# Second layer's first five weight pieces in three passes: where VectorE's low halves go and how the modulation rows are spread

**Profiler page.** The page is one execution under the profiler, slowest core; times in us unless marked ns, Lnnn a source line. Parts: engine busy times, 40 slices in busy tenths (PEclk is TensorE's granted clock), DMA queues, the critical chain, the costliest instruction groups (busy, mean ns, idle before and its releaser), DMA issues.

```text
span 2130.6 us, 24722 instructions
## 1 busy us (share of the span) xinstructions
PE 1992.8 (94%) x9388; PEld 1588.8 (75%) x9388; DVE 1617.9 (76%) x2030; ACT 1118.0 (52%) x1130; POOL 85.4 (4%) x134
## 2 busy tenths in 40 slices
PE   8999899999899997999998998899999777999996
PEld 4677688888647776888878775788888664888885
DVE  1787688899557868988886185889988555898896
ACT  1223376777222334777753372577776341667773
POOL 1111000000111100000000000000000000000000
PEclk9999899999999998999998999899999998999998
DMA  9777678999884854989994501688989411899992
GB/s 381 287 289 293 208 265 331 361 356 359 318 313 170 321 177 184 377 321 356 359 348 156 201 1 40 252 325 322 352 315 360 145 61 50 311 349 342 359 359 116
DMA packets 56414, 574.65 MB, mean 270 GB/s; under 512 B 5856, under 2 KB 9952, under 8 KB 24032
## 3 DMA queue, kind: packets, MB, share of 16 engines
q1 hardware_dynamic: 34704, 500.19, 62.3%
q0 software_dynamic: 15264, 59.78, 7.6%
q10 hardware_dynamic: 6320, 12.97, 1.8%
HBM read 569.77 MB, written 3.15 MB: 269 GB/s over the span
## 4 chain that ended last, share of the span: by engine, by line
PE 70%; issue 18%; DVE 9%; ACT 2%; DMA 1%; POOL 0%; DVEq 0%; ACTq 0%; POOLq 0%; SPq 0%
PE bank L787 68%; DVE ring_parts L1933 2%; PE bank L819 2%; DVE mix L2075 1%; DVE work L1933 1%; DMA consts<-in_cst 1%; DVE mix L1933 1%; ACT work L1463 1%; DVE small L1933 1%; DMA ring<-in_weights 0%; ACT mix L1463 0%; DVE oT L2111 0%; DVE work_parts L1933 0%; DVE mix L2427 0%; ACT xT L1463 0%
## 5 line engine op out<-in xcount | busy, mean ns | idle before, releaser
L1933 DVE TENSOR_TENSOR ring_parts<-ring,hi_ring_parts 128x2048 fp32r<-128x2048 f32 x422 | 947.9, 2284 | 101.9 <-ACT hi_ring_parts L1463 101.1
L1463 ACT ACTIVATE hi_ring_parts<-ring 128x2048 fp32r<-128x2048 f32 x422 | 797.5, 1913 | 268.7 <-PE bank L787 202.1
L787 PE MATMUL bank<-hi_ring_parts,tokens 128*128 128x512 f32 x2048 | 662.8, 393 | 3.0 <-DVE mix L1933 1.7
L787 PEld LDWEIGHTS bank<-hi_ring_parts,tokens 128*128 128x128 f32 x2048 | 384.6, 188 | 84.9 <-DVE mix L1933 3.4
L787 PE MATMUL bank<-ring_parts,tokens 128*128 128x512 f32 x1024 | 399.1, 390 | 0.0
L787 PE MATMUL bank<-hi_ring_parts,work_parts 128*128 128x512 f32 x1024 | 326.4, 390 | 0.0
L1463 ACT ACTIVATE work<-bank 128x512 f32<-128x512 f32 (+6 forms) x207 | 108.8, 527 | 278.6 <-PE bank L787 266.5
L787 PEld LDWEIGHTS bank<-hi_ring_parts,work_parts 128*128 128x128 f32 x1024 | 192.2, 188 | 40.0
L787 PEld LDWEIGHTS bank<-ring_parts,tokens 128*128 128x128 f32 x1024 | 192.6, 188 | 37.6
L787 PE MATMUL bank<-ring_parts,work_parts 128*128 128x512 f32 x512 | 199.3, 389 | 0.0
L787 PE MATMUL bank<-ring,xT 128*128 128x512 f32 (+2 forms) x352 | 138.4, 552 | 1.6 <-DVE xT L2451 1.6
(11 more groups left out here) (230 smaller groups left out, 2253.3 us busy)
## 6 DMA issues: line engine op xcount, KB each, us to landing
ring<-in_weights SPq DMA_DIRECT2D x237, 2048.0 KB, 8.2
hi_ring<-in_ada POOLq DMA_DIRECT2D x38, 512.0 KB, 12.3
mod_rows<-in_ada POOLq DMA_DIRECT2D x25, 512.0 KB, 5.8
work<-in_ada POOLq DMA_DIRECT2D x22, 512.0 KB, 5.9
work<-in_vecs POOLq DMA_DIRECT2D x8, 1024.0 KB, 5.3
mix<-in_ada POOLq DMA_DIRECT2D x11, 512.0 KB, 6.1
work<-bias_rows ACTq DMA_DIRECT2D x4, 1024.0 KB, 8.2
ring<-in_weights SPq DMA_DIRECT2D x2, 1024.0 KB, 8.3
```

What stands on the lines that cost most here:

```text
L787: ins = nc.tensor.matmul(o, lhsT, rhs, start=start, stop=stop)
L1463: return nc.scalar.activation(o, i, f, **kw)
L1933: return v.tensor_tensor(o, a, b, op)
```

**Starting point.**

| what | us |
|---|---|
| three runs, median | 2136.43 |
| lowest and highest | 2132.14, 2138.69 |
| profiled execution, its own time | 2132.45 |
| its span | 2130.6 |
| TensorE busy in the span | 1992.8 (94%) |
| VectorE busy | 1617.9 (76%) |
| ScalarE busy | 1118.0 (52%) |
| POOL busy | 85.4 (4%) |

**Computes.**

```python
for l in range(DEPTH):
    q, k, v, r, a_low, u, v_sgu = split_proj(x @ w_in[l])
    y_gla = gla_group(q, k, v, r, a_low, w_a2[l], b_a[l], gla_norm_g[l])
    y_sgu = sgu_group(u, v_sgu, w_s[l], b_s[l], sgu_ln_g[l], sgu_ln_b[l])
    h = jnp.concatenate([y_gla, y_sgu], axis=-1) @ w_out[l]
    x = layer_norm(DN_ALPHA * x + h, ln_g[l, 0], ln_b[l, 0])
    ...
```

**Modification.** In the second layer the five pieces go in three passes. The transposed input is split into xT (high) and the first half of mix's storage (low). The gate product stays in float32 and is made on the high and on the low half, and stands first. ScalarE rounds qk as soon as the layer before is done, v behind the input's high halves, r behind q, sv behind the gate's logarithm and u behind r's two activations. VectorE makes the low halves of each piece ahead of the rows of that stretch. As `hi_ring` is now in use, the early rows of this layer get five homes in `work` in place of the eight. Of the rows of layer 1, "gate" has 12 in place of 14, in two groups of six, and "query" 12 in place of 10. ScalarE waits for the rows before it writes the memory keys over those homes. Layer 0 is as before.

```diff
@@ -65,10 +65,10 @@
 ADA_COLS = 6 * D // P
 ADA_EACH = 1
 ADA_LOADS = ADA_COLS // ADA_EACH
-ADA_FRONT = 8
+ADA_FRONT = [8, 5]
 ADA_LATE = 5
 ADA_PLAN = [{"key": 2, "gate": 4, "mixed": 2, "out": 4, "query": 8, "xo": 4},
-            {"key": 3, "gate": 7, "mixed": 1, "out": 4, "query": 5, "xo": 4}]
+            {"key": 3, "gate": 6, "mixed": 1, "out": 4, "query": 6, "xo": 4}]
...
@@ -77,6 +77,7 @@
...
+SECOND_LAYER = "qk/ v/ r/ sv/ u/ xk0 xk1 out0/ out1/ xv0 xq0/ xq1/ xv1 xo0/ xo1/".split()
 FIRST_LAYER = "qk v r sv u xk0 xk1 out0/ out1/ xv0 xq0/ xq1/ xv1 xo0/ xo1/".split()
 EVEN_LAYER = "q c/ kw/ mq/ ck cv mk/ mv/ out0 out1".split()
 ODD_LAYER = "c sq/ sk/ up out0 out1".split()
@@ -86,7 +87,7 @@
 
     halves, parts, base = [], {}, {}
     for tag, first in MOE_FIRST.items():
-        linear = {"e": EVEN_LAYER, "o": ODD_LAYER}.get(tag, FIRST_LAYER)
+        linear = {"0": FIRST_LAYER, "1": SECOND_LAYER, "e": EVEN_LAYER, "o": ODD_LAYER}[tag]
         for m, name in enumerate(linear, first - len(linear)):
             if name.endswith("/"):
                 parts[f"{tag}.{name[:-1]}"] = (m, len(halves))
@@ -333,6 +334,7 @@
         gg = cut(oT[:, :, :].rearrange("p a b -> p (a b)"), 0, NT, 256)
         x_parts = [oT_parts[:, :, :], cut(mix_parts[:, :, :].rearrange("p a b -> p (a b)"), 0, DC, S)]
         o_parts, q_parts = [oT_parts[:, :, :], xT_parts[:, :, :]], [xT_parts[:, :, :], oT_parts[:, :, :]]
+        in_parts = [xT_parts[:, :, :], x_parts[1]]
         gE = cut(oT[:, :, :].rearrange("p a b -> p (a b)"), 512, NT, 256)
         gkd = cut(oT[:, :, :].rearrange("p a b -> p (a b)"), 1024, NCHUNK, 256)
         states = cut(xT[:, :, :].rearrange("p a b -> p (a b)"), 0, NCHUNK, 2, 256)
@@ -442,13 +444,16 @@
         nm, den = sm("nm", 2, 2), sm("den", 2, 2)
         decay = sm("decay", 2, NCHUNK)
         alow = sb("alow", S)
-        ada_homes = [hi_plain[:, j // 2, j % 2 * D:(j % 2 + 1) * D] for j in range(ADA_FRONT)] + \
-            [mod_rows[:, 0, :], mod_rows[:, 1, :], cut(work, GL + 2048, D), cut(work, GL + 3584, D), mix[:, 0, :]]
+        ada_homes = [hi_plain[:, j // 2, j % 2 * D:(j % 2 + 1) * D] for j in range(ADA_FRONT[0])] + \
+            [mod_rows[:, 0, :], mod_rows[:, 1, :], cut(work, GL + 2048, D), cut(work, GL + 3584, D), mix[:, 0, :]] + \
+            [cut(work, at, D) for at in (2048, 3072, 4096, 5120, 13312)]
 
         def ada_slot(l, k):
 
             early = ADA_EARLY[l]
-            return k % ADA_FRONT if k < early else ADA_FRONT + (k - early) % ADA_LATE
+            if k < early:
+                return k % ADA_FRONT[l] + (0, ADA_FRONT[0] + ADA_LATE)[l]
+            return ADA_FRONT[0] + (k - early) % ADA_LATE
 
         def ada_full(l, k):
 
@@ -508,7 +513,7 @@
         rstd_ready = sem("rstd_ready")
         dve_steps, act_steps, pool_steps = sem("dve_steps"), sem("act_steps"), sem("pool_steps")
         att_max, att_exp, att_prob = sem("att_max"), sem("att_exp"), sem("att_prob")
-        ada_loaded = [sem(f"ada_loaded{j}") for j in range(ADA_FRONT + ADA_LATE)]
+        ada_loaded = [sem(f"ada_loaded{j}") for j in range(sum(ADA_FRONT) + ADA_LATE)]
         ada_summed = sem("ada_summed")
         c_loaded = sem("c_loaded")
         x_half, x_row = sem("x_half"), sem("x_row")
@@ -1212,21 +1217,33 @@
 
             def first_layer(l):
                 tg = f"{l}"
+
+                def projected(n):
+                    if l == 0:
+                        w = columns(piece())
+                        for T in range(NT):
+                            natural(f"{tg}.{n}.{T}", T, lambda c: w[:, c, :])
+                    else:
+                        w = split_piece(f"{tg}.{n}")
+                        for T in range(NT):
+                            product(f"{tg}.{n}.{T}", [(0, 512, P, moving(w, T, 0, 512, in_parts))])
+
                 if l == 0:
                     queries_and_keys(tg)
                     pe.wait_ge(setup_loaded, 32)
+                wl = pr("w_alow", 2, DC * 16)[:, l, :].rearrange("p (c n) -> p c n", c=DC)
+                if l == 0:
+                    product(f"{tg}.alow", [(0, S, GATE_RANK, [(wl[:, c, :], xT[:, c, :]) for c in range(DC)])])
                 else:
                     for q in range(DC // 2):
                         ready(f"{l - 1}.turn3.{q}")
-                    w = columns(piece())
-                    transposed(f"{tg}.q", [lambda c, m=m: w[:, c, m * P:(m + 1) * P] for m in range(2)])
-                    product(f"{tg}.k", [(T * 256, (T + 1) * 256, P, [(xT[:, c, T * P:(T + 1) * P], w[:, c, 256:512])
-                                                                   for c in range(DC)]) for T in range(NT)])
-                wl = pr("w_alow", 2, DC * 16)[:, l, :].rearrange("p (c n) -> p c n", c=DC)
-                product(f"{tg}.alow", [(0, S, GATE_RANK, [(wl[:, c, :], xT[:, c, :]) for c in range(DC)])])
-                w = columns(piece())
-                for T in range(NT):
-                    natural(f"{tg}.v.{T}", T, lambda c: w[:, c, :])
+                    release[0] += owed[0]
+                    owed[0] = 0
+                    product(f"{tg}.alow", [(0, S, GATE_RANK, [(wl[:, c, :], t[:, c, :].bitcast(F32)) for c in range(DC) for t in in_parts])])
+                    w = split_piece(f"{tg}.qk")
+                    product(f"{tg}.q", [(m * S, (m + 1) * S, P, still(w, m, in_parts)) for m in range(2)])
+                    product(f"{tg}.k", [(T * 256, (T + 1) * 256, P, moving(w, T, 256, 256, in_parts)) for T in range(NT)])
+                projected("v")
 
                 def memory_values(q):
                     w = columns(piece())
@@ -1238,11 +1255,6 @@
                     for j in range(2):
                         transposed(f"{tg}.xk.{2 * q + j}",
                                    [lambda c, m=m: w[:, c, m * P:(m + 1) * P] for m in (2 * j, 2 * j + 1)], src=memT)
-
-                def projected(n):
-                    w = columns(piece())
-                    for T in range(NT):
-                        natural(f"{tg}.{n}.{T}", T, lambda c: w[:, c, :])
 
                 ready(f"{tg}.alow")
                 wa = pr("w_a2", 2, 256)[0:GATE_RANK + 1, l, :]
@@ -1770,22 +1782,35 @@
             for l in range(DEPTH):
                 tg = f"{l}"
                 if l:
-                    turned(f"{l - 1}.turn3")
+                    act.wait_ge(ov_done, 1)
+                    split(f"{tg}.qk")
+                    turned_high(f"{l - 1}.turn3", in_parts[0])
+                    split(f"{tg}.v")
+                    whole(alow[0:GATE_RANK, :], f"{tg}.alow")
                 whole(gqT, f"{tg}.q", scale=0.125)
-                whole(alow[0:GATE_RANK, :], f"{tg}.alow")
+                if l == 0:
+                    whole(alow[0:GATE_RANK, :], f"{tg}.alow")
+                else:
+                    split(f"{tg}.r")
                 for T in range(NT):
                     whole(gv[:, T, :], f"{tg}.v.{T}")
                 act.wait_ge(gla_abs, l + 1)
                 step(fn(gE, gE, ACT.Exp, scale=-1.0))
                 fn(gE, gE, ACT.Ln, bias=1.0).then_inc(gla_log, 1)
+                if l:
+                    split(f"{tg}.sv")
                 for T in range(NT):
                     whole(gr[:, T, :], f"{tg}.r.{T}", ACT.Silu)
+                if l:
+                    split(f"{tg}.u")
                 for T in range(NT):
                     whole(sv[:, T, :], f"{tg}.sv.{T}", ACT.Gelu_apprx_tanh)
                 whole(gE, f"{tg}.rem", ACT.Exp)
                 whole(decay, f"{tg}.dec", ACT.Exp)
                 for T in range(NT):
                     whole(su[:, T, :], f"{tg}.u.{T}", ACT.Gelu_apprx_tanh)
+                if l:
+                    act.wait_ge(ada_summed, ADA_COLS * l + ADA_EARLY[l] - 2 * ADA_PLAN[l]["mixed"])
                 for j in range(4):
                     whole(xkT[:, 2 * j:2 * j + 2, :], f"{tg}.xk.{j}")
                     if j == 0:
@@ -2508,10 +2533,16 @@
             for l in range(DEPTH):
                 tg = f"{l}"
                 if l:
-                    turned(f"{l - 1}.turn3")
+                    turned_low(f"{l - 1}.turn3", *in_parts)
+                    split(f"{tg}.qk")
+                    split(f"{tg}.v")
+                    modulation(l, ADA_PLAN[l]["key"])
                 p_ = bank(f"{tg}.k")
                 drained(f"{tg}.k", v.tensor_copy(gk, p_[:, :].rearrange("p (t n) -> p t n", t=2)))
-                modulation(l, ADA_PLAN[l]["key"])
+                if l:
+                    split(f"{tg}.r")
+                else:
+                    modulation(l, ADA_PLAN[l]["key"])
 
                 p_ = bank(f"{tg}.z")
                 z = p_[:, :].rearrange("p (t n) -> p t n", t=2)
@@ -2521,7 +2552,13 @@
                 tell(gla_abs)
                 dve.wait_ge(gla_log, l + 1)
                 tt(gg, gg, gE, ALU.subtract).then_inc(gla_g, 1)
-                modulation(l, ADA_PLAN[l]["gate"])
+                if l:
+                    split(f"{tg}.sv")
```

(7 more changed lines are left out.)

**Estimate beforehand.** TensorE's unbroken 112.08 us bounded the kernel before; changed, VectorE sets S. 654.95 + 33.0 + 1.8 = 689.75 against 684.75, 5.0 us slower, so 2136.43 + 5.0 = 2141.4 us; range 2131 to 2148.

**After the run.** Change in run time: +0.33%.

| | before | changed |
|---|---|---|
| median of the runs beside each other | 2135.74 us (11 runs) | 2141.9 us (11 runs) |
| lowest and highest | 2132.14 to 2138.93 | 2139.34 to 2146.94 |
| ratio, 95% interval | | 1.0033 [1.0024, 1.0042] |
| profiled execution, its own time | 2132.45 | 2139.34 |
| its span | 2130.6 | 2137.5 |

The changed kernel is 0.3% slower, and the interval leaves out 1: 2136.43 x 1.0033 is 2143.5. The forecast of 2141.4 stands for a ratio of 1.0023, between the two.

A forecast was written before the change was run, and what follows sets the result against it.

The forecast's parts named there:

- Start and order up to z: Second layer's start to z: TensorE starts at 573.3, gate product to 580.4, z to 603.9, waiting for no low halves.
- TensorE in three passes: Second layer's five pieces save 14.5 us; less 3.6 for the gate product and 0.5 for the start, 10.4.
- VectorE from z on: Behind z nothing hides VectorE: low halves of sv end at 614.55, 10.65 us after z.
- S: Time at which VectorE has the gating values ready: 649.49 before, 646.55 with rows in time, 654.95 forecast.
- The two waits: VectorE waits 4.2 us for the sixth row of the second and third six, from a landing time of 8.5.
- rule of turns: DMA engines alternate queues packet by packet: row lands with the piece, two waits of 3.3 us, +3.2 for +5.0.
- The clock: TensorE idle 8 to 9 us before S, clock then 0.50: mixing products 1.8 us longer, bounds 0 to 3.6.
- The sum: Output projection's transposes at 689.75 against 684.75: 5.0 us slower, 0.23%, median 2141.4.
- The rows come in time: Rival: rows land before the weight piece, S stays 646.55, 5.2 us faster or 3.4 with slow clock; chance 0.17.
- The rows wait out the piece: Rival: sixth rows of second and third six land after 11.4 us, two waits of 7.1, 10.8 slower; chance 0.22.
- TensorE stays the bound: Rival: VectorE keeps ahead of TensorE in the second layer, 10.4 us faster, 2126.0; chance 0.03.
- Other edits: Two more rows before the query projection's attention fit VectorE's 3.59 us idle time; ScalarE's wait before memory keys costs nothing.

The follow-up runs named there:

- four rows moved: Changed kernel with four of the twelve rows behind the gate moved between the low halves of r and z: 2130.13 us, ratio to before 0.9958; again 2124.55 us, 0.995.
- the repeat: The changed kernel measured again without edits, on the chip of three other runs: 2140.95 us, ratio to the kernel before 1.0019.
- the high half: Changed kernel with the gate product made from the input's high half only, 8 matmuls in place of 16: 2138.78 us, ratio to before 1.0005.
- the half row: Changed kernel with the sixth row of the second and third six loaded for 64 of 128 partitions: 2142.55 us, ratio to before 1.003.
- The sixth home: Changed kernel with one more home for the second layer's early rows, six in place of five: 2131.2 us, ratio to before 0.9976.
- the late release: Changed kernel with TensorE freeing r and sv only with the second half of the next piece: 2135.22 us, ratio to before 0.9997.
- the rows first: Changed kernel with six rows ahead of the low halves of sv and six ahead of those of u: 2136.5 us, ratio to before 0.9991.
- the three passes: Changed kernel with four rows moved, plus the gate product on split weights, 24 matmuls for 16: 2125.35 us, ratio to before 0.9947.

**Where the prediction was right, and what it missed.**

Point by point, with 0.71 added to the times of the changed profile.

- **Start and order up to z: right.** Forecast: gate product at 573.3, z's bank with VectorE at 603.9. Measured 573.30 and 604.07. The doubled gate product ran at full clock in this profile, as the forecast took it to; in some others it did not (below).
- **TensorE in three passes: right.** The window of the first piece behind r reads, in the view by windows, with a matmul of each neighbour in it:

```profile
614.50:625.40 10.90, 10.90 (x50) 9.04 (x49) 6.30 (x13) 6.11 (x6) 2.63 (x5) 1.00 0.89 334
```

  The version with four rows moved shows that the saving was real, 9.3 us of 10.4.
- **VectorE from z on: right.** Low halves of sv forecast to end at 614.55, measured 614.56. The agreement to 0.01 is luck: z came 0.17 later, and from z to that end it took 10.49 for 10.65. TensorE does not stand ahead of sv, and stands 2.95 us ahead of u; that stall was forecast, and it costs nothing, as TensorE waits at S anyway. In the first six one row waits 0.74 us, and VectorE is still 2.46 us early for the key copy, as forecast.
- **The two waits: right in kind and place, 10% too small.** Forecast 4.2 each, from a landing time of 8.5; measured 4.60 and 4.57 (4.29 and 5.25 in the repeat), from 8.87 and 8.84. That 8.5 came so near is luck in part: it is the middle of four rows (7.1 to 11.4) that met pieces at other distances, while the landing goes with the piece, and pieces at these two points took 8.2 to 10.3 us in the changed kernel, its repeat and the runs with the high half and the half row. The sixth home and the late release show that these waits are the loss: without both the kernel is 0.9976, with most of both gone (1.96 us left, and 1.43 for ScalarE) 0.9997. By the Trainium skill's rule of turns (the section named above) I had 3.3 us per wait, with the row landing when the piece does. The row does land within 0.7 us of the piece, 624.15 to 623.5, but the piece took 8.7 us, not 8.2, and had left 0.44 us ahead, not 0.6. These three (0.65, 0.5 and 0.16) make up the 1.3 us between 3.3 and 4.6. What my reading of the rule left out is that the row's packets start only about 4 us after its issue, so that a part of them goes out behind the piece.
- **S: 655.80 for a forecast of 654.95.** 0.77 of the difference is the waits.
- **The clock: right in kind, too small.** Forecast 1.8 us on the mixing products, measured 1.84 on these and 0.64 more on the first memory piece. So the term is 2.5, still inside its bounds of 0 to 3.6.
- **The sum.** From S to the transposes 35.35 us for 34.8, and the transposes at 691.15 for 689.75: 6.4 us slower than before by this stretch for 5.0, and 6.9 by the whole span. By the two ratios it is 7.0 and 4.1. "Within 0.3%" was the likeliest case, and the first comparison lies just beyond it, the repeat within. The mis-sized terms are the waits (0.8) and the clock (0.6).
- **The rivals.** "The rows come in time" was the right account of what was lost: the version with a sixth home is that rival made true, and by its ratio of 0.9976 it stands at 2131.3 on the forecast's scale, inside the 2131.2 to 2133.0 given for it. "The rows wait out the piece" had the right picture, as the row lands just behind the piece in every run, but not its 11.4 us: the pieces at these two points took 8.7 and 8.6. "TensorE stays the bound" was priced at 2126.0 and given little; with four rows moved it came true in nearly this size, ratios of 0.9958 and 0.995, which are 9.0 and 10.7 us for its 10.4. So its price was right, and its condition is less work behind z and no wait there.
- **Other edits at nothing: right for TensorE.** At the query projection the idle time of VectorE ahead of xo0's low halves falls from 3.59 to 1.29 us, as forecast. A little later VectorE has two new waits for rows, which the forecast did not have:

```profile
751.76 1.23 DVE L2438 CUSTOM_DVE_ANT_0 mod_rows<-mod_rows,silu_row 128x1024 f32<-128x1024 f32 x1 [0.34 <-DMA mod_rows<-in_ada]
...
754.44 1.23 DVE L2438 CUSTOM_DVE_ANT_0 work<-work,silu_row 128x1024 f32<-128x1024 f32 x1 [1.45 <-DMA work<-in_ada]
```

  They cost TensorE nothing: from the output transposes to its products on `work` behind the query projection (776.76, before 771.09) it takes 86.3 us in both profiles. The rest of the span adds 0.5 us (6.9 less 6.4): 0.7 less ahead of the stretch and 1.2 more behind it, which was not traced to a cause.

**What to carry to other kernels.**

When a buffer ring is cut, look at each group of uses that is longer than the ring: its last member waits for its own first, and the wait is a whole landing time less the work between. That landing time is the one beside whatever is issued at the same moment, and one event can set off both: here VectorE ends the low halves of u at 629.81, TensorE takes the piece at 629.91 and so frees a slot for the next one (issued at 630.85), and VectorE sums the first row and so frees its home (issued at 631.25). If the engine that does the summing is idle somewhere else for long enough, as here for 5.16 us, moving a third of the rows there can remove the wait, the work from the critical path, and the slow clock behind it at once.

**What the runs showed of the hardware.**

- A 512 KB load issued 0.44 us behind a 2 MB one takes 8.9 us where the same load at the same place takes 3.5 without it. Its packets start some 4.2 us after its issue (1.0 to 1.5 without it), and from then on the two queues' packets go out in nearly equal numbers (42 to 38 in 2 us). A 256 KB load in its place took as long, 10.0 us beside a piece of 10.3.
- TensorE's clock after idle time: 4.83 us without work ended at 0.53 and 8.06 us at 0.50, and cost the mixing products 1.7 to 1.8 us. After 0.35 us it was at 1.00, and they took 2.05 us. After the shorter 2.95 us ahead of u, which follow two small products, it was at 0.50 too, for 2.8 us (629.9 to 632.7); after 2.52 us at the same place, with the gate product from the high half, at 0.51 for 6.3 us (629.7 to 636.0).
- Behind the same 16 transposes at 0.50 and 1.6 to 1.7 us of idle time, the next product starts at different clocks in different profiles: 1.00 in the changed kernel, its repeat, the sixth home, the late release and the kernels with four rows moved; 0.50 over the first 1.8 us and 0.69 over the whole 5.1 us with the high half alone; 0.50 over the first 3.3 us with the rows first, and nearly the same with the half row; 0.50 over 5.1 us with the three passes. Whether the kind of product has a part in the last was not tested. This moves one execution by 1.5 to 2.2 us, as much as the smaller experiments here were to show, so one profile of such an edit is not enough.
